# Interleaving the second attention's turns with its gate's products

### What is the reference?

```python
proj = h @ w_in[l]
u_x, u_g, q, k, v, g_lru, g_att = jnp.split(proj, split_idx, axis=-1)
...
z = jnp.einsum('bqhd,bkhd->bhqk', q_blk, k).astype(jnp.float32) * scale
causal = key_pos[None, :] < q_pos[:, None]
log_1m = jnp.where(causal, jax.nn.log_sigmoid(-z), 0.0)
suffix = lax.cumsum(log_1m, axis=3, reverse=True) - log_1m
att = jnp.where(causal, jnp.exp(jax.nn.log_sigmoid(z) + suffix), 0.0)
return jnp.einsum('bhqk,bkhd->bqhd', att.astype(v.dtype), v)
...
merged = jax.nn.sigmoid(g_lru) * (y_lru @ w_br_lru[l]) + jax.nn.sigmoid(g_att) * (y_att @ w_br_att[l])
```

### What was edited?

Each of the 16 turns now also makes a sixteenth of the gate's products. So that the gate's sums need two banks of PSUM rather than four, its weights are loaded in column halves: the first four units give columns 0 to 511, the next four columns 512 to 1023. The gate is kept in the slot of the queries (`gate_halves`). The transposes of all turns go to one bank (5), and the weighed values to one (4). The mask is added by a product of rounded identity and rounded mask on TensorE, into the scores' sum. The splits of eight units move into the even turns, and the transposes of `p` ahead of the last weighing.

```diff
-          + [("row", "w_in_2", s, c * D) for c in (4, 5, 6) for s in range(4)]
+          + [("row", "w_in_2", s, c * D) for c in (4, 5) for s in range(4)]
+          + [("half", "w_in_2", s, 6 * D + 512 * n) for n in range(2) for s in range(2)]
...
+                elif kind == "half":
+                    sp.dma_start(s.rearrange("p (c n) -> p c n", c=4), pcn(w[j * 512:(j + 1) * 512, c0:c0 + 512]))\
+                        .then_inc(slab2(m)[0], 16)
...
 # ScalarE
+            s.activation(ident_r, ident[:], ACT.Copy).then_inc(ev("scalar_mark"), 1)
+            s.activation(strict_r, strict, ACT.Copy).then_inc(ev("scalar_mark"), 1)
...
-                act.wait_ge(ev("z_masked"), n + 1)
+                act.wait_ge(ev("z_scores"), n + 1)
...
+            def gate_of_att(n):
+                act.wait_ge(ev("unit_used"), U1 + U_GATT + 4 * (n + 1))
+                for t in range(TT):
+                    s.activation(gate_halves[:, t, n, :], ps[:, 6 + t, :], ACT.Sigmoid).then_inc(ev("g_att_ready"), 1)
 
             sigmoids(0)
-            gate_of_lru(0)
+            for t in range(TT):
+                gate_of_lru(t)
             for n in range(HEADS2):
+                if n == 8:
+                    gate_of_att(0)
                 if n + 1 < HEADS2:
                     sigmoids(n + 1)
-                if n == 0:
-                    gate_of_lru(1)
                 keys = (n % TT + 1) * P
                 act.wait_ge(ev("att_turned"), n + 1)
                 if n >= 2:
                     act.wait_ge(ev("y_att"), n - 1)
-                s.activation(attT(n % 2)[:, 0:2 * keys], ps[:, (4, 7)[n % 2], 0:2 * keys], ACT.Copy)\
+                s.activation(attT(n % 2)[:, 0:2 * keys], ps[:, 5, 0:2 * keys], ACT.Copy)\
                     .then_inc(ev("attT_ready"), 1)
-            for k in range(8):
-                high2(U_GATT + 3 + k)
+                if n % 2 == 0:
+                    high2(U_GATT + 3 + n // 2)
...
 # VectorE
-            mask(0)
+            def take_values(j):
+                dve.wait_ge(ev("y_att"), 2 * j + 2)
+                v.tensor_copy(zk[:, j, :], ps[:, 4, 0:S]).then_inc(ev("y_att_taken"), 1)
             for n in range(HEADS2):
-                if n + 1 < HEADS2:
-                    mask(n + 1)
                 dve.wait_ge(ev("sigm_done"), 2 * n + 1)
                 ... the two scans ...
+                if qt == TT - 1 and j:
+                    take_values(j - 1)
                 ... the weighting, att_ready ...
-                if qt == TT - 1 and j:
-                    v.tensor_copy(zk[:, j - 1, :], ps[:, 5 + (j - 1) % 2, 0:S]).then_inc(ev("y_att_taken"), 1)
+                if n % 2 == 0:
+                    low2(U_GATT + 3 + n // 2)
...
 # TensorE
-                    last = mm(ps[:, 2 * b + h, 0:keys], zq[r_, j, qt * P:(qt + 1) * P], zk[r_, j, 0:keys],
-                              start=True, stop=True)
+                    mm(ps[:, 2 * b + h, 0:keys], zq[r_, j, qt * P:(qt + 1) * P], zk[r_, j, 0:keys],
+                       start=True, stop=False, skip_group_check=True)
+                for h in range(2):
+                    last = mm(ps[:, 2 * b + h, keys - P:keys], ident_r, strict_r, start=False, stop=True,
+                              skip_group_check=True)
...
+            def gate_rows(n, t):
+                i = n // 2
+                un = U_GATT + i
+                nh, c = i // 4, 2 * (i % 4) + n % 2
+                if n % 2 == 0 and t == 0:
+                    pe.wait_ge(ev("unit_split"), U1 + un + 1)
+                if n == 8:
+                    pe.wait_ge(ev("g_att_ready"), t + 1)
+                tk = slice(t * P, (t + 1) * P)
+                last = triple_rows(ps[:, 6 + t, :], xh2[:, c, tk], xl2[:, c, tk], un % NB, n % 2, c == 0,
+                                   c == DC - 1)
+                if n % 2 and t:
+                    used_after(last)
...
                 if n + 2 < HEADS2:
                     z_scores(n + 2)
+                if n == 0:
+                    pe.wait_ge(ev("g_lru_ready"), TT)
+                    gate_rows(n, 0)
                 pe.wait_ge(ev("att_ready"), n + 1)
-                if n >= 2:
-                    pe.wait_ge(ev("attT_ready"), n - 1)
+                if n:
+                    pe.wait_ge(ev("attT_ready"), n)
                 ... the transposes, att_turned ...
                 if n:
+                    gate_rows(n, 0)
                     weigh_values(n - 1)
+                gate_rows(n, 1)
+                if n == HEADS2 - 1:
+                    ... the transposes of p, p_turned ...
             weigh_values(HEADS2 - 1)
-            for c in range(DC):
-                token_unit(U_GATT + c, c, 0, xh2, xl2, 4, c == 0, c == DC - 1)
-                used_after(token_unit(U_GATT + c, c, 1, xh2, xl2, 4, c == 0, c == DC - 1))
```

More of the change, by code:

```diff
@@ L137, in build @@
                     "overflow_known", "lambda_abs", "ple_root"),
-            scalar=("meta_std", "router_high", "mix_std", "group_exp", "pair_exp", "lambda_exp"),
+            scalar=("meta_std", "router_high", "mix_std", "group_exp", "pair_exp", "lambda_exp", "ident_rounded", "strict_rounded"),
             tensor=("angles", "kpe_swapped", "mix_sums", "routed", "ranks"))
@@ L273, in att_buf @@
             return big[:, at:at + 512]
+        ident_r, strict_r = (router[:].rearrange("p c n -> p (c n)")[:, k * P:(k + 1) * P] for k in range(2))
+        gate_halves = big[:, Z0 + 2 * SLAB:Z0 + 3 * SLAB].rearrange("p (n t d) -> p t n d", n=2, t=TT)
+        z_of = lambda b, keys: ps[:, 2 * b:2 * b + 2, 0:keys]
         def attT(b):
@@ L344, in pack2 @@
             s = slot(m % RING2)
-            if SLABS2[m][0] == "row":
+            if SLABS2[m][0] in ("row", "half"):
                 return s[:, j * D:(j + 1) * D], buf
@@ L936, in _ @@
             half_of = lambda t, b: t[:, 4 * b:4 * b + 4, :]
+            act.wait_ge(*const("strict"))
+            s.activation(ident_r, ident[:], ACT.Copy).then_inc(ev("scalar_mark"), 1)
+            s.activation(strict_r, strict, ACT.Copy).then_inc(ev("scalar_mark"), 1)
             for k in range(48):
@@ L982, in sigmoids @@
                     act.wait_ge(ev("att_ready"), n - 1)
-                act.wait_ge(ev("z_masked"), n + 1)
-                zz = ps[:, 2 * b:2 * b + 2, 0:keys]
+                act.wait_ge(ev("z_scores"), n + 1)
                 beta = att_buf(b).rearrange("p (h k) -> p h k", h=2)[:, :, 0:keys]
                 omb = att_buf(2 + b).rearrange("p (h k) -> p h k", h=2)[:, :, 0:keys]
-                s.activation(omb, zz, ACT.Sigmoid, scale=-SCALE2).then_inc(ev("sigm_done"), 1)
-                s.activation(beta, zz, ACT.Sigmoid, scale=SCALE2).then_inc(ev("sigm_done"), 1)
+                s.activation(omb, z_of(b, keys), ACT.Sigmoid, scale=-SCALE2).then_inc(ev("sigm_done"), 1)
+                s.activation(beta, z_of(b, keys), ACT.Sigmoid, scale=SCALE2).then_inc(ev("sigm_done"), 1)
+            def gate_of_att(n):
+                act.wait_ge(ev("unit_used"), U1 + U_GATT + 4 * (n + 1))
+                for t in range(TT):
+                    s.activation(gate_halves[:, t, n, :], ps[:, 6 + t, :], ACT.Sigmoid).then_inc(ev("g_att_ready"), 1)
             sigmoids(0)
-            gate_of_lru(0)
+            for t in range(TT):
+                gate_of_lru(t)
             for n in range(HEADS2):
+                if n == 8:
+                    gate_of_att(0)
                 if n + 1 < HEADS2:
                     sigmoids(n + 1)
-                if n == 0:
-                    gate_of_lru(1)
                 keys = (n % TT + 1) * P
@@ L1000, in _ @@
                     act.wait_ge(ev("y_att"), n - 1)
-                s.activation(attT(n % 2)[:, 0:2 * keys], ps[:, (4, 7)[n % 2], 0:2 * keys], ACT.Copy)\
+                s.activation(attT(n % 2)[:, 0:2 * keys], ps[:, 5, 0:2 * keys], ACT.Copy)\
                     .then_inc(ev("attT_ready"), 1)
-            for k in range(8):
-                high2(U_GATT + 3 + k)
-                if k == 2:
-                    highs("p2", [HH[:, c, :] for c in range(2)], S)
+                if n % 2 == 0:
+                    high2(U_GATT + 3 + n // 2)
+            highs("p2", [HH[:, c, :] for c in range(2)], S)
             highs_in_place("y_lru", [zg[:, c, :] for c in range(DC)], [xh2[:, c, :] for c in range(DC)],
                            (ev("unit_used"), U1 + U_BRL))
+            gate_of_att(1)
             for k in range(8):
                 high2(U_BRL + 3 + k)
[L1013 to L1016, removed]
             act.wait_ge(ev("y_att_taken"), DC)
@@ L1681, in _ @@
                     .then_inc(ev("att_ready"), 1)
-                if qt == TT - 1 and j:
-                    dve.wait_ge(ev("y_att"), 2 * j)
-                    v.tensor_copy(zk[:, j - 1, :], ps[:, 5 + (j - 1) % 2, 0:S]).then_inc(ev("y_att_taken"), 1)
-            dve.wait_ge(ev("y_att"), HEADS2)
-            v.tensor_copy(zk[:, DC - 1, :], ps[:, 5 + (DC - 1) % 2, 0:S]).then_inc(ev("y_att_taken"), 1)
```

(52 more changed lines are left out.)

### What does the profiler show before the change?

One profiled execution on the slowest core, in us unless ns is written; L12 is line 12 of the kernel. 1 busy time (PEld: TensorE's weight loads), 2 busy tenths in 40 slices (PEclk: granted clock), 3 DMA queues, 4 the chain that ended last, 5 costly groups with the idle time before them and its releaser, 6 DMA issues.

```text
span 922.3 us, 13373 instructions
## 1 busy us (share of the span) xinstructions
PE 809.6 (88%) x5468; PEld 645.0 (70%) x5468; DVE 490.6 (53%) x813; ACT 380.0 (41%) x633; POOL 48.5 (5%) x114
## 2 busy tenths in 40 slices
PE   6989999997867666759999998799999999999985
PEld 5967878764434333339999884477887999999864
DVE  5785648411110030074926677855776666666655
ACT  5564558210000100065466745445444544444444
POOL 5000030101010011000000000000000000000000
PEclk9998999999898888779999997999999999999988
DMA  9941163799999999995437551065455556555001
GB/s 281 375 173 46 47 242 147 289 412 422 421 421 422 420 420 422 398 287 184 137 110 301 184 196 45 15 236 183 163 169 172 186 193 195 194 191 183 1 0 46
DMA packets 75949, 205.80 MB, mean 223 GB/s; under 512 B 5720, under 2 KB 48896, under 8 KB 63600
## 3 DMA queue, kind: packets, MB, share of 16 engines
q1 hardware_dynamic: 67406, 150.44, 45.7%
q0 software_dynamic: 8480, 54.49, 14.6%
q10 hardware_dynamic: 2, 0.00, 0.0%
HBM read 203.87 MB, written 1.05 MB: 222 GB/s over the span
## 4 chain that ended last, share of the span: by engine, by line
PE 66%; DMA 17%; DVE 9%; ACT 4%; issue 2%; SPq 0%; POOL 0%; ACTq 0%; DVEq 0%
DMA big<-in_w_gate 15%; PE ps L2020 10%; PE ps L2021 10%; PE ps L2022 10%; PE ps L1814 8%; PE ps L1815 7%; PE ps L1816 7%; PE ps L2133 5%; DMA big<-in_w_in 3%; DVE big L1673 1%; PE ps L2114 1%; DVE WL L1103 1%; ACT WH L638 1%; PE ps L2296 1%; ACT WH L629 1%
## 5 line engine op out<-in xcount | busy, mean ns | idle before, releaser
L1111 DVE TENSOR_TENSOR WL<-big,WH 128x1024 fp32r<-128x1024 f32 x154 | 187.0, 1224 | 122.1 <-ACT WH L638 120.7
L638 ACT ACTIVATE WH<-big 128x1024 fp32r<-128x1024 f32 x154 | 160.7, 1054 | 87.1 <-PE ps L2022 86.6
L1814 PE MATMUL ps<-XH,WH 128*128 128x256 f32 (+1 forms) x640 | 187.5, 293 | 1.3 <-DVE WL L1103 0.7
L1815 PE MATMUL ps<-XL,WH 128*128 128x256 f32 (+1 forms) x640 | 183.2, 286 | 0.0
L1816 PE MATMUL ps<-XH,WL 128*128 128x256 f32 (+1 forms) x640 | 183.1, 286 | 0.0
L1814 PEld LDWEIGHTS ps<-XH,WH 128*128 128x128 f32 x640 | 123.6, 193 | 6.9 <-issue 4.8
L1815 PEld LDWEIGHTS ps<-XL,WH 128*128 128x128 f32 x640 | 123.8, 193 | 0.8
L1816 PEld LDWEIGHTS ps<-XH,WL 128*128 128x128 f32 x640 | 123.7, 193 | 0.0
L2133 PE MATMUL ps<-big 128*32 128x256 f32 x1024 | 77.4, 468 | 49.7 <-DMA big<-in_w_gate 26.7
L2133 PEld LDWEIGHTS ps<-big 128*32 128x32 f32 x1024 | 42.9, 134 | 85.5 <-issue 75.4
L2020 PE MATMUL ps<-WH,XH 128*128 128x512 f32 x240 | 95.7, 399 | 3.1 <-issue 1.1
(11 more groups left out here) (396 smaller groups left out, 1085.5 us busy)
## 6 DMA issues: line engine op xcount, KB each, us to landing
big<-in_w_in SPq DMA_DIRECT2D x35, 1024.0 KB, 9.7
big<-in_w_gate SPq DMA_DIRECT2D x16, 1024.0 KB, 16.0
big<-in_w_up SPq DMA_DIRECT2D x16, 1024.0 KB, 16.3
big<-in_w_gate POOLq DMA_DIRECT2D x16, 1024.0 KB, 18.9
big<-in_w_up POOLq DMA_DIRECT2D x16, 1024.0 KB, 19.5
big<-in_w_down SPq DMA_DIRECT2D x16, 1024.0 KB, 16.8
big<-in_w_down POOLq DMA_DIRECT2D x16, 1024.0 KB, 19.5
big<-in_w_mlp_up SPq DMA_DIRECT2D x16, 1024.0 KB, 5.5
```

The lines of the kernel that those rows point to most:

```text
L638: s.activation(dst, src, ACT.Copy).then_inc(ev("unit_high"), 1)
L1111: v.tensor_tensor(dst, src, h.bitcast(F32), ALU.subtract).then_inc(ev("unit_split"), 1)
L1814: mm(o, h, rh, start=first, stop=False, skip_group_check=skip)
L1815: mm(o, h, rl, start=False, stop=False, skip_group_check=skip)
```

### What were the times without the change?

| what | value |
|---|---|
| median of three runs | 923.64 us |
| the profiled execution's own time; span of its profile | 924.16 us; 922.3 us |
| busy: PE, DVE, ACT | 88%, 53%, 41% of the span |
| granted clock, 536 to 552; 560 to 590; 590 to 610 | 1.00; 0.77; 0.91 |
| busy in 560 to 590 (30 us): PE, DVE, ACT | 24.58, 26.89, 16.94 us |
| first turn's transposes start | 559.49 us |
| last turn's transposes start | 594.14 us |
| first product of the recurrent branch starts | 620.73 us |

### What did the forecast say?

It took a loop through ScalarE and VectorE, not TensorE, as the bound: 64.0 us of turns, tail 5.5 and 2 more make 71.5 against 61.2, plus some 3 for the clock; 936.5 us predicted, range 926 to 948.

### Faster or slower?

Run time went up by 2.6%.

The kernel after takes 947.72 us (median of 4 runs, 945.79 to 950.44) against 923.02 us before (median of 4 runs, 921.11 to 929.21): a ratio of 1.0263, 95% interval 1.0227 to 1.0298. It is 24.7 us slower.

The account below looks back on a forecast made before the run.

Parts of the forecast that it names:

- VectorE, not TensorE, sets the loop: Even turn's transposes to odd turn's: copy, ScalarE's high half, VectorE's low half, scans, value copy and weighting take 5.5 us together.
- From there to the next even turn: Odd turn's transposes to next even turn's: transposes and weighing 0.95, scores with masks 0.55, gate products twice 0.68; together 2.85 us.
- The clock: In the interleaved loop, a 2.6 us TensorE idle gap per pair lowers the granted clock, costing some 3 us more.
- The sum: First to last transposes 7 x 8.35 + 5.5 = 64.0 us; with the later terms 71.5 against 61.2, 10 us more.
- The tail: After the last transposes: gate, last weighing, p's transposes and first split, about 5.5 us.
- 2 us for the sigmoids and the later start: The half's sigmoids at turn 8 and the stage's later start add about 2 us.
- If the split didn't hold the scans: Interleaved loop without that hold: 5.9 us for two turns, stage 8 to 12 us shorter, about 913 us.

### Why the prediction had the side right and the size too small

The kernel became 24.7 us slower; the prediction was 13 us slower, with a range up to 24 us slower (948 us; 947.72 were measured). The main cause: in each even turn VectorE splits a weight unit that nothing needs yet ahead of the scans of the next turn, and waits for ScalarE's half of it, which comes only after this turn's transposes. TensorE, which now has the gate's products in its queue too, then stands idle 1.9 us or more in each of the eight pairs, and runs the turn behind each gap at about half clock. With nothing changed but the low half moved one turn later, the time fell from 947.72 to 920.49 us.

- *VectorE, not TensorE, sets the loop: the split stands ahead of the next turn's scans and waits for ScalarE.* Right. Predicted from the even turn's transposes to the odd turn's: 5.5 us; measured 5.47 (571.07 to 576.54). The 0.34 us for the value copy stand in no row shown; in the trace of the kernel before it starts at 581.38 and the next operation at 581.72. TensorE has 3.59 us of work in this half, not 2.9, so its gap is 1.88 us and not 2.6.
- *From there to the next even turn, where TensorE is in line, 2.85 us at the full clock.* Two things were wrong here. At the full clock it takes 3.26 us (with the gap filled, 574.45 to 577.71): a group of three rounded products between the attention's own takes 0.88 us (571.23 to 572.11 in the kernel after), not the 0.68 us of the unbroken gate. The scores with their masks take 0.70 us for 0.55, and the transposes and the weighing 0.78 for 0.95. And this half doesn't run at the full clock but at 0.64, and takes 4.70 us.
- *The clock: an idle gap in each pair, "some 3 us more".* This is the term that failed, by about four times. The prediction took the fall of the kernel before, 0.77 over 560 to 590, as its measure; there it was one slow stretch (0.54 over 560 to 575). In the kernel after the clock falls anew in every pair. With the gap filled by useless products the granted clock was 1.00 and the kernel took 935.99 us, so the half clock in the loop costs 11.7 us. The Trainium skill, page "TensorE: Matmul & The Clock Gate", section "HAM oscillation — how this bites in real kernels", describes such a loop, in which each pass waits for a DMA of some 3 to 5 us, the array is throttled again, and the next pass starts slow. Here the trace agrees on the pattern, with 4.70 us for the turn behind a gap against 3.26, but shows it at gaps of 1.9 us.
- *The sum.* First to last transposes: 64.0 us predicted, 76.7 measured, which is 7 pairs of 10.2 rather than 8.35 us and the last 5.5. The tail from there to the next branch took 7.3 us, not 5.5. With the gap filled, so at the full clock, the two took 66.4 and 5.8 us, together 72.2 against 71.5 predicted with its 2 us for the sigmoids and the later start. So the working without the clock was near, and that the measured time still lies in the range, 0.3 us under its top, is due to the range's width and not to the 3 us for the clock.
- *If the split didn't hold the scans, 5.9 us for two turns, a stage 8 to 12 us shorter, and about 913 us.* The mechanism was right, the size not: 6.64 us and 920.49 us. Of the 6.64 us the gate's products take 3.53 (2.72 predicted), the masks on TensorE 0.54 (0.2 predicted) and the attention's own products 2.57 (3.0 predicted). The stage became 8.2 us shorter, the low end, and its first transposes start 2.3 us later than before (561.82 against 559.49).

The difference at the start of the next branch, counted from the first transposes, can be put together from the runs. With no wait in the loop it comes after 53.1 us (561.82 to 614.87), 8.2 less than the 61.2 before: this is what interleaving is worth within this stage. The chain with the split at full clock, as with the gap filled (560.61 to 632.81, 72.2 us), adds 19.1. The half clock adds the last 11.9 to reach 84.1. Behind it the branch's slow start adds 1.7 us more, against 301.7 us from there to the end where the branch started at full clock.

The 920.49 us are only 0.4% below the kernel before, although in its profile the branch starts 5.9 us earlier. The two profiled executions themselves took 918.51 and 924.16 us, 5.7 us apart, and the medians are 2.4 us apart: the first lies 2.0 us below its kernel's median, the second 1.3 us above its own. So of the 5.9 us some 3.3 are a difference between single executions, whose source was not followed up. The mask's move to TensorE was not timed by itself.

### What carries over to other kernels?

Where work is prepared for later (here the split of a unit six turns ahead), put it in an engine's queue behind what the next step needs: an engine that works in order makes early work as urgent as its place in the queue. When stages are interleaved, follow one loop across all engines from a step back to itself and add the durations up, at full clock and with each gap of TensorE priced by how the work behind it runs. If moving one link shortens such a loop less than expected, look for the next wait of the same instruction. Here ScalarE's high half, put ahead of the copy of the transposes, then waited for its buffer to be released by the last product that reads it, and the kernel took 934.31 us, where the low half moved one turn later had given 920.49.

### What did the runs show of the hardware?

- An idle gap of 1.9 us or more (up to 2.9) in a loop of 10.2 us was enough to halve TensorE's clock for most of the next turn, in all eight pairs. With the high half ahead of the copy, gaps of 0.6 us in a loop of 7.4 us were not, and the three of 2.35 to 2.53 us were. Fourteen useless products in each gap left gaps of at most 1.32 us, kept the clock at 1.00 and made the kernel 11.7 us faster.
- The length of a gap does not settle it alone. Each of the three kernels just named, the one with the gap filled too, waits 2.16 us ahead of the next branch and starts it at a granted clock of 0.59. With the low half one turn later the same gap of 2.16 us was followed by the full clock (1.00 from 614.87 to 619.00).
- Rounded products of 512 columns take 0.23 us each in an unbroken row, but three of them between full-precision products take 0.88 us rather than 0.68 (571.23 to 572.11 in the kernel after), at the full clock.
